# A hybrid attention and pooling decoder layer on eight cores: attention in 26 steps, 16-column back products, and a last group tile by tile

### What is the reference?

```python
h = x * (1 + sc1) + sh1
q, k, v, pool_in, ga, gb = split(h @ w_in)          # 768, 768, 768, 1024, 1024, 1024 columns
# A: 3 head groups (window, dilation) = (128,1), (512,4), (2048,16), 4 heads of 64 each,
#    softmax over the block of 128 keys and the block before it, with ALiBi;
#    the three groups are mixed by their softmax denominators
branch_a = att @ w_branch_att
# B: 4 channel groups of 256, windows w = 2, 4, 8, 16
pm = trailing_mean(u, w) - u
branch_b = (per_group(pm @ w_pool_group) * pool_scale) @ w_branch_pool
mixer = (sigmoid(ga) * branch_a + sigmoid(gb) * branch_b) @ w_out
x = layer_norm(ALPHA * x + g1 * mixer)
h2 = x * (1 + sc2) + sh2
ffn = (silu(h2 @ w_gate) * (h2 @ w_up)) @ w_down     # d_ff = 2816
out = layer_norm(ALPHA * x + g2 * ffn)
```

### What was edited?

Attention no longer runs phase by phase but in 26 steps across the six phases. A step does `out` for the two pairs of blocks of two steps before, then `scores` of two pairs, then the fill, with the softmax of a head (an addition on VectorE and an exponential on ScalarE) put between its units. The slots for probabilities grow from 6 to 8 for each head. All four pool projections and the bands of two pool groups lie in the last phase. The product with the block before has 16 columns in place of 128. The last of the three channel groups of the last half runs tile by tile: all of tile 0 first, then tile 1, whose down products, statistics and LayerNorm go in two parts of 256 columns. Its `w_gate` and `w_up` blocks are loaded into the tile `hT`.

```diff
-LAG = 2
-NPT = 6
+NPT = 8
...
-        def att_phase(ph, fill, vroll):
-            scores, out = att_parts(ph)
-            n = 8 + LAG
-            share = spread(fill, n)
-            for i in range(n):
-                if i < 8:
-                    scores(i)
-                for f in share[i]:
-                    f()
-                if i >= LAG:
-                    o = i - LAG
-                    out(o)
-                    if o >= 1 and vroll:
-                        vroll[o - 1]()
-            if vroll:
-                vroll[7]()
+        def att_all(fills):
+            parts = [att_parts(ph) for ph in range(6)]
+            vnext = {ph: v_units(ph // 2 + 1, ACT) for ph in (1, 3)}
+            for t in range(26):
+                fill = list(fills[t])
+                if t >= 2:
+                    po, so = divmod(t - 2, 4)
+                    for pr in (2 * so, 2 * so + 1):
+                        parts[po][1](pr)
+                    if po in vnext:
+                        ready = 8 if so == 3 else 2 * so + 1
+                        vu = vnext[po]
+                        fill += vu[:ready - (8 - len(vu))]
+                        del vu[:ready - (8 - len(vu))]
+                post = []
+                if t < 24:
+                    ph, sp = divmod(t, 4)
+                    for pr in (2 * sp, 2 * sp + 1):
+                        post += parts[ph][0](pr)
+                n = max(len(fill), 1)
+                for i in range(max(n, len(post))):
+                    if i < len(post):
+                        post[i]()
+                    if i < len(fill):
+                        fill[i]()
...
                         for s_ in range(4):
                             tau = 1 + 4 * tq + s_
...
+                            mm(s_ * 128, 128, tau, 2 if opening else 0, True, opening)
+                            if not opening:
+                                mm(s_ * 128, 16, tau - 1, 1, False, True)
+                        k.group(fns, reads=[aU[ui], r_bands], writes=[ps_reg[bk]])
...
+        def closing_group(b, t0, bg):
+            f0, f1 = FGROUPS[-1]
+            nf = f1 - f0
...
+            run([f1_unit(b, f0, fl, 0, st) for fl in range(nf)], bg, 1)
...
+                f2_unit(b, nf, m, 0, slots, False)()
+                stats_feed((b, 2, 0), m, 0, 512)
+            units = [f1_unit(b, f0, fl, 1, st) for fl in range(nf)]
...
+            run(units[2:], bg, 2)
+            for q in range(2):
+                c0 = 512 + 256 * q
+                for m in range(KC):
+                    f2_unit(b, nf, m, c0, slots, False, 256)()
+                    stats_feed((b, 2, 1 + q), m, c0, 256)
...
+            stats_flush()
+            ln_moments((b, 2, 2), 0, 256)
+            ln_rstd((b, 2, 2), 0, 256)
+            return bg + ln2_steps(b, t0, 768, 256, 0)
...
+            last = spread(pj[0] + pj[1] + bd[0] + pj[2] + bd[1] + pj[3], 6)
+            for i in range(4):
+                last[2 + i] = last[2 + i] + nu[2 * i:2 * i + 2]
+            att_all(fills + last)
...
-            run(pj[2] + bd[1] + pj[3] + bd[2] + bd[3], bg, 1)
+            run(bd[2] + bd[3], bg, 1)
```

More of the change, by code:

```diff
@@ L294, in actT_ap, with actT_regs @@
             return t4b(fl * 1024 + off, [[1, n]])
-        def actT_regs(fl, off):
-            return aT4.R((fl * 1024 + off) // 2, 256)
+        def actT_regs(fl, off, n=512):
+            return aT4.R((fl * 1024 + off) // 2, n // 2)
         def sg_ap(off, n, p0=0, np_=P):
@@ L328, in build_program @@
         tl_pg = Tl(k.sem("dpg"))
+        tl_h = [Tl(k.sem(f"dh{i}")) for i in range(8)]
         plan = []
@@ L364, in wv, with rw @@
         def wv(slot, kk, c0, n):
+            if slot >= NW:
+                return hT[:, slot - NW, kk * 256 + c0: kk * 256 + c0 + n]
             return wring[:, slot, kk * 256 + c0: kk * 256 + c0 + n]
+        def rw(slot):
+            return r_hT[slot - NW] if slot >= NW else [r_w[slot]]
         def sc(t, m, b):
@@ L596, in scores, with soft @@
                 k.group(fns, reads=qkr, writes=[ps_reg[sbk[0]], ps_reg[sbk[1]]])
-                for e_ in range(2):
+                def soft(e_):
                     h = g * 4 + 2 * hp + e_
@@ L720, in u, with mm @@
                         bk = new_bank()
+                        fns = []
+                        def mm(c0, n, tau, band, first, final):
+                            fns.append(lambda: nc.tensor.matmul(
+                                psum[bk][:, c0:c0 + n], u_t[:, ui, tau, cc * 128:(cc + 1) * 128], bands_t[:, pg_ * 3 + band, 0:n],
+                                start=first, stop=final))
                         for s_ in range(4):
                             tau = 1 + 4 * tq + s_
[L723 to L727, removed]
+                            opening = hf == 0 and tau == 1
+                            mm(s_ * 128, 128, tau, 2 if opening else 0, True, opening)
+                            if not opening:
+                                mm(s_ * 128, 16, tau - 1, 1, False, True)
+                        k.group(fns, reads=[aU[ui], r_bands], writes=[ps_reg[bk]])
                         regs = aT2.R(pc * 1024 + tq * 512, 512)
@@ L786, in build_program, with stats_feed @@
         stat = {}
-        def stats_feed(key, m, yoff):
-            yreg = aT1.R(yoff, 512)
-            ysrc = aT1.A(yoff, [[1, 512]])
+        def stats_feed(key, m, c0, w):
+            yoff = m * 1024 + c0
+            yreg = aT1.R(yoff, w)
+            ysrc = aT1.A(yoff, [[1, w]])
             i0 = 2 * (feed["n"] % 3)
             feed["n"] += 1
-            k.op(ACT, lambda: nc.scalar.copy(ybs_t[:, i0, :], ysrc), reads=yreg, writes=[r_ybs[i0]])
-            k.op(ACT, lambda: nc.scalar.activation(ybs_t[:, i0 + 1, :], ysrc, AF.Square), reads=yreg, writes=[r_ybs[i0 + 1]])
-            feed["q"].append((key, m, i0))
+            k.op(ACT, lambda: nc.scalar.copy(ybs_t[:, i0, 0:w], ysrc), reads=yreg, writes=[r_ybs[i0]])
+            k.op(ACT, lambda: nc.scalar.activation(ybs_t[:, i0 + 1, 0:w], ysrc, AF.Square), reads=yreg, writes=[r_ybs[i0 + 1]])
+            feed["q"].append((key, m, i0, w))
             while len(feed["q"]) > 2:
@@ L799, in stats_pe @@
         def stats_pe():
-            key, m, i0 = feed["q"].pop(0)
+            key, m, i0, w = feed["q"].pop(0)
             if m == 0:
@@ L804, in stats_pe @@
                 bk = stat[key][j]
-                k.group([lambda bk=bk, j=j: nc.tensor.matmul(psum[bk][:, :], onesm[:], ybs_t[:, i0 + j, :], start=(m == 0), stop=(m == KC - 1))],
+                k.group([lambda bk=bk, j=j: nc.tensor.matmul(psum[bk][:, 0:w], onesm[:], ybs_t[:, i0 + j, 0:w], start=(m == 0), stop=(m == KC - 1))],
                         reads=[r_ybs[i0 + j], r_ones], writes=[ps_reg[bk]])
@@ L810, in stats_flush, with ln_moments @@
                 stats_pe()
-        def ln_moments(key, tt):
+        def ln_moments(key, si, w=512):
             bm, bq = stat[key]
[L814 to L818, removed]
+            s1 = 2 + 2 * si
+            k.op(ACT, lambda: nc.scalar.copy(st_t[:, s1, 0:w], psum[bm][:, 0:w]), reads=[ps_reg[bm]], writes=[r_st[s1]])
+            k.op(ACT, lambda: nc.scalar.activation(st_t[:, 0, 0:w], psum[bm][:, 0:w], AF.Square), reads=[ps_reg[bm]], writes=[r_st[0]])
@@ L835, in ln_scale, with ln_center @@
[L835 to L839, removed]
+        def ln_center(m, c0, w, si):
+            yoff = m * 1024 + c0
+            yap, yreg = aT1.A(yoff, [[1, w]]), aT1.R(yoff, w)
+            k.op(DVE, lambda: nc.vector.tensor_tensor(yap, yap, st_t[:, 2 + 2 * si, 0:w], ALU.subtract),
+                 reads=yreg + [r_st[2 + 2 * si]], writes=yreg)
@@ L841, in ln1_chunk, with ln_scale @@
+        def ln_scale(m, c0, w, si):
+            yoff = m * 1024 + c0
+            yap, yreg = aT1.A(yoff, [[1, w]]), aT1.R(yoff, w)
+            k.op(DVE, lambda: nc.vector.tensor_tensor(yap, yap, st_t[:, 1 + 2 * si, 0:w], ALU.mult),
+                 reads=yreg + [r_st[1 + 2 * si]], writes=yreg)
         def ln1_chunk(b, m, tt):
-            ln_scale(m, tt)
+            ln_scale(m, tt * 512, 512, tt)
             yoff = m * 1024 + tt * 512
@@ L848, in ln1_steps @@
         def ln1_steps(b, tt):
-            cen = [lambda m=m: ln_center(m, tt) for m in range(KC)]
+            cen = [lambda m=m: ln_center(m, tt * 512, 512, tt) for m in range(KC)]
             fin = [lambda m=m: ln1_chunk(b, m, tt) for m in range(KC)]
@@ L866, in x1_chunks, with ln2_steps, fin @@
             return [mk(m) for m in range(KC)]
[L868 to L881, removed]
+        def ln2_steps(b, t0, c0, w, si):
+            def fin(m):
+                ln_scale(m, c0, w, si)
+                yoff = m * 1024 + c0
+                yap, yreg = aT1.A(yoff, [[1, w]]), aT1.R(yoff, w)
+                k.op(ACT, lambda: nc.scalar.activation(yap, yap, AF.Identity, bias=prm[:, 3, m:m + 1], scale=prm[:, 2, m:m + 1]),
+                     reads=yreg + [r_const], writes=yreg)
+                oi = oix[0]
```

(139 more changed lines are left out.)

17 lines of the change are left out of this document (7 added, 10 removed).

### What does the profiler show before the change?

How to read it: one execution, slowest core, us unless ns; L and a number is a source line. 1 busy time by engine, 2 the same in 40 slices (tenths; PEclk the granted TensorE clock), 3 DMA queues, 4 the chain that set the end, 5 groups by cost and what they waited for, 6 DMA issues and landing times.

```text
span 2016.1 us, 33562 instructions; the slowest of 8 cores (2013.8 to 2016.1 us)
## 1 busy us (share of the span) xinstructions
PE 1941.8 (96%) x11808; PEld 998.1 (50%) x11808; DVE 891.0 (44%) x1417; ACT 781.1 (39%) x1343; POOL 139.8 (7%) x268
## 2 busy tenths in 40 slices
PE   1999999999999999999999999999999999999995
PEld 0566654444446544444455566444444664444442
DVE  0446643552326435525265664354232553552326
ACT  0555532641026326410266553255101632651026
POOL 1110100000000000100000000000000000000000
PEclk9999999999999999999999999999999999999998
DMA  9965843444345635557451125344444473444432
GB/s 193 229 96 101 149 123 63 74 79 78 67 81 126 157 63 115 84 115 158 73 121 38 33 54 133 68 74 64 74 83 77 102 189 64 74 71 72 77 64 84
DMA packets 58962, 193.49 MB, mean 96 GB/s; under 512 B 6832, under 2 KB 6832, under 8 KB 57520
## 3 DMA queue, kind: packets, MB, share of 16 engines
q0 software_dynamic: 38016, 136.20, 40.7%
q1 hardware_dynamic: 20784, 55.14, 8.5%
HBM read 300.24 MB, written 18.87 MB: 158 GB/s over the span
## 4 chain that ended last, share of the span: by engine, by line
PE 95%; DMA 2%; DVE 1%; ACT 1%; issue 1%; POOL 0%; DVEq 0%; ACTq 0%; SPq 0%; POOLq 0%
PE ps L372 84%; PE ps L1024 4%; PE ps L805 3%; PE ps L621 2%; PE ps L594 1%; DMA T<-xT 1%; DMA wring<-w_ada 1%; DVE T L832 1%; DVE T L838 0%; PE ps L415 0%; DVE T L939 0%; ACT sg_t L985 0%; ACT u_t L507 0%; ACT hT L468 0%; POOL wring L189 0%
## 5 line engine op out<-in xcount | busy, mean ns | idle before, releaser
L372 PE MATMUL ps<-T,wring 128*128 128x512 bf16 x4864 | 1078.5, 379 | 4.2 <-ACT sg_t L985 4.2
L372 PEld LDWEIGHTS ps<-T,wring 128*128 128x128 bf16 x4864 | 475.7, 98 | 578.9 <-issue 6.7
L372 PE MATMUL ps<-hT,wring 128*128 128x512 bf16 x1792 | 413.9, 381 | 13.8 <-ACT hT L468 13.4
L985 ACT ACTIVATE sg_t<-ps 128x512 f32<-128x512 f32 x176 | 103.2, 596 | 553.3 <-PE ps L372 546.5
L986 DVE TENSOR_TENSOR T<-ps,sg_t 128x512 bf16<-128x512 f32 x176 | 120.2, 691 | 421.1 <-PE ps L372 379.7
L939 DVE SCALAR_TENSOR_TENSOR T<-ps,GA,T 128x512 f32<-128x512 f32 x256 | 192.1, 750 | 208.5 <-PE ps L372 206.4
L372 PEld LDWEIGHTS ps<-hT,wring 128*128 128x128 bf16 x1792 | 170.0, 98 | 219.2 <-issue 26.8
L372 PE MATMUL ps<-wring,hT 128*128 128x256 bf16 x1856 | 214.3, 273 | 2.1 <-ACT u_t L507 1.7
L372 PEld LDWEIGHTS ps<-wring,hT 128*128 128x128 bf16 x1856 | 184.3, 107 | 23.8 <-issue 2.9
L608 DVE TENSOR_TENSOR T<-ps,bias_t 128x256 f32<-128x256 f32 (+1 forms) x232 | 107.0, 499 | 61.7 <-PE ps L594 47.1
L613 ACT ACTIVATE T<-T 128x256 bf16<-128x256 f32 (+1 forms) x232 | 104.0, 478 | 69.8 <-DVE T L608 63.1
(11 more groups left out here) (80 smaller groups left out, 1072.0 us busy)
## 6 DMA issues: line engine op xcount, KB each, us to landing
wring<-w_gate POOLq DMA_DIRECT2D x44, 512.0 KB, 6.6
wring<-w_up POOLq DMA_DIRECT2D x44, 512.0 KB, 7.0
T<-xT SPq DMA_DIRECT2D x32, 512.0 KB, 9.5
wring<-w_down POOLq DMA_DIRECT2D x32, 512.0 KB, 7.2
outT<-T SPq DMA_DIRECT2D x64, 256.0 KB, 4.3
T<-xT SPq DMA_DIRECT2D x14, 1024.0 KB, 11.3
wring<-w_ada POOLq DMA_DIRECT2D x24, 512.0 KB, 8.8
wring<-w_pi POOLq DMA_DIRECT2D x16, 512.0 KB, 6.2
```

What stands on the lines that cost most here:

```text
L372: fns = [lambda lhsT=lhsT, rhs=rhs, i=i: nc.tensor.matmul(psum[bank][:, cols[0]:cols[1]], lhsT, rhs, start=(i == 0), stop=(i == n - 1)) fo ...
L985: k.op(ACT, lambda: nc.scalar.activation(sg_t[:, si, :], psum[bg][:, :], AF.Silu), reads=[ps_reg[bg]], writes=[r_sg[si]])
```

### How long did it take before?

| what | value |
| --- | --- |
| time, median of 3 | 2016.94 us (2016.87 to 2017.34) |
| profiled execution: its time, its span | 2017.5 us, 2016.1 us |
| spans of the 8 cores | 2013.8 to 2016.1 us |
| TensorE busy (products) | 1941.8 us, 96%, 11,808 products |
| TensorE weight loads busy | 998.1 us, 50% |
| VectorE, ScalarE, GpSimd busy | 891.0, 781.1, 139.8 us |
| HBM read, written | 300.24 MB, 18.87 MB |
| chain that ended last | TensorE 95%, DMA 2% |

### Did it help?

About level: a run takes 0.41% less time than it did.

The changed kernel takes 2009.0 us (median) where the kernel before takes 2017.2 us beside it: a ratio of 0.9959 with a 95% interval of 0.9945 to 0.9974. That is 8.2 us, and 28 were forecast; 2009.0 lies above the range. Some executions of every kernel here run several per cent longer, with a lower clock on one half of the chip, and the ratios leave them out.

A forecast was written before the change was run, and what follows sets the result against it. TensorE was taken to bound the kernel nearly everywhere, so gains had to come from cheaper TensorE work or the end. Attention 15, back products 7 and the end 6 summed to 28 us: 1989 us, range 1976 to 2004.

The forecast's parts named there:

- That TensorE bounds the kernel, and that cheaper TensorE work shows in the end: Whole kernel: TensorE busy 1941.8 of 2016.1 us, so a gain must come from cheaper TensorE work or the end.
- VectorE works in bursts now and may hold TensorE up here and there; I take 3 us back: Attention steps: deduction of 3 us from about 18 us for VectorE holding TensorE up, leaving 15.
- That a pause costs its own length: Last group: two pauses before its down products, charged about 1 us each, with no clock term.
- Fewer changes of shape in attention, 15 us net: Attention: fewer array shape changes at about 0.1 us save 0.3 to 0.5 us in each of 48 steps; 15 us net.
- The back products, 7 us: Bands: 240 products with the block before, at 16 columns, some 30 ns cheaper each; 7 us.
- The closing part, 6 us net: Last group and end: half-width chunks shorten the end; two pauses and dearer 256-column products pay; 6 us net.
- The gain at the tail: After the last product: 6.6 us less in centering and scaling, about 2 us less in the statistics ahead.
- The way to a slower kernel: 32 dilated-group steps: one 1.09 us VectorE addition open in each, 35 us more, 2024 us; slower overall 0.04.
- the three terms: Whole kernel: attention steps 15 us, back products 7 us, the end 6 us net; sum 28 us.

### Why was the prediction wrong?

The forecast was 1989 us, 28 less than before, and the kernel took 2009.0. The main cause is shown. The change puts four band units alone into one attention step of each sequence. They need little TensorE time and much of VectorE's, so TensorE stood still for more than 4 us in the course of that step, its clock fell from 2.4 to 1.2 GHz, and the projections behind the gap ran at half speed. With these bands put between projections and nothing else changed the kernel took 1998.4 us in place of 2009.0. The second cause is the same kind of thing in the closing part: below the gate and up products of the last tile ScalarE's logarithm of the LayerNorm, with its two table loads, sets a multiplication back by 2.7 us, and the LayerNorm's steps, two after each unit, close VectorE and ScalarE into a ring of 3.58 us, slower than TensorE's 3.45, that keeps the delay; a pause of 4.4 us follows, and again half the clock. With a slower pace of the LayerNorm there the kernel took 2004.0 us, and with both moves 1993.5. Of the 20 us between the forecast and the measurement 15.5 lie in these three places.

**That TensorE bounds the kernel, and that cheaper TensorE work shows in the end:** right for the kernel before, but it was carried over to an order of work in which it does not hold. The step that failed is "VectorE works in bursts now and may hold TensorE up here and there; I take 3 us back". The burst was seen, but it was priced over all steps at once; in the one step of each sequence that holds bands alone it cost 10.6 us with the clock (2009.0 less 1998.4). The diff shows that the units are dealt out four to a step and that the third step of the last phase gets bands only. Against some 2 us of bands, sums and scores on TensorE stand 2.2 us of additions, four bias additions of 0.4, two evacuations of 0.7 and two corrections of 0.2, and the next step needs the PSUM banks that they read. That sum could have been made ahead. (Two steps later bands stand alone again, but no scores and bias additions come with them, and TensorE waited only 0.1 us there.)

**That a pause costs its own length:** the price of a pause left out the clock. The granted clock was 0.50 for about 7 us at each of the three places, counting from the idle part. TensorE was busy for roughly 4, 6 and 5 us of these; if half of that is lost at half speed, it is some 7 us in all, an estimate that no run separates from the waits. The rest of the 15.5 us is waits that are gone with both moves. The kernel before lists a clock of 1.00 in all windows up to its last product, but its trace had a price to read. Behind the 13.4 us wait at its start sixteen 512-column products took 6.05 us, to 54.56, where the next sixteen took 3.45, to 61.50 (the windows list 1.00 there too, so the spacing of the products tells more than that column):

```profile
48.51 6.21 PE L372 MATMUL ps<-hT,wring 128*128 128x512 bf16 x16 [13.36 <-ACT hT L468]
...
58.05 3.62 PE L372 MATMUL ps<-hT,wring 128*128 128x512 bf16 x16
```

The change brings pauses into places where work follows them.

**Fewer changes of shape in attention, 15 us net:** right in kind. The forecast took 0.1 us for each change between the shapes in which the array is used, five fewer for two pairs of blocks with v. A step with two units of the projection of v became 0.63 us shorter, where 0.5 was forecast. With both moves made, attention put back into phases took 2004.4 us in place of 1993.5, so the steps with the pool work in them are worth 10.9 us; in the kernel as changed the pauses ate 10.6 us of such a gain. Waits of some 2 us remain in the attention of each sequence even with both moves, about as much as the missing 4 us, but no run shows that they are it.

**The back products, 7 us:** the product with the block before has 16 columns in place of 128. The single price was right (31 ns, forecast some 30), but the sum was taken as if all 240 lay on the path. With 128 columns put back into the kernel with both moves it took 1997.3 us in place of 1993.5, so they are worth 4 us, or 5 by the ratios to the kernel before; in the traces the first halves of the sequences give 1.9 us where 3.4 were due, so a part of them is covered by waits there. The Trainium skill, "TensorE: Matmul & The Clock Gate", section "Wait — 56ns, not 53.3ns?", says that products never start less than about 25 ns apart however few columns they have. The trace agrees: 16 full products at 56 ns and 16 short ones make 1.30 us if a short one takes 25 ns.

**The closing part, 6 us net:** wrong in sign by the traces, which show 298.8 us from the last product with the attention output to the end where it was 295.9. The gain at the tail came as forecast, 7.9 us against 8.6. The cost was mis-sized: two pauses before the down products, forecast at "about 1 us each", were 1.2 and 4.4 us, some 2.5 us (an estimate, as above) went to the clock, and one more pause of 1.25 us came behind a table load of ScalarE. With one LayerNorm step after each unit in place of two, the two pauses are 2.3 us together, near the forecast, and the closing part is worth 3 us (2007.2 without it, 2004.0 with it so mended).

**The way to a slower kernel** that the prediction named, one addition of VectorE left open in every step of the dilated groups, did not come: in the steps other than that with the bands the waits for VectorE are below 1 us or not there. VectorE's additions were part of what filled the one step that failed.

One small gain was not forecast: in the second half of each sequence the bands waited 1.4 us for evacuations before (0.32, 0.19 and 0.87 us in the first sequence), and the timeline after shows none there.

That the kernel with both moves, at 1993.5 us, comes within 4.5 us of the forecast is in part luck. Priced one by one, the three terms are 10.9, 4 to 5 and 3 us, 18 to 19 where 28 were forecast; the gain is 23.7 us because of others that were not, 2.8 us of them from the waits for evacuations (two sequences), the rest unexplained.

### What carries over to other kernels?

When work is dealt out in equal numbers of units, add up each step by engine, and not the average over the phase: units that are short on the bounding engine and long on another make a hole when they come together, and the remedy is to interleave them with long ones. A hole in TensorE is dearer than its length as soon as its clock falls, so count the work behind it at half speed. Background work that is put under a matmul stage in two engines with queues in order can close into a ring; sum one lap of it (here 3.58 us) against one unit of TensorE (3.45 us) before choosing its pace, and leave room in it: a lap that is no shorter than a unit never works off a delay (here 2.67 us) that something else has opened.

### What did the runs show of the hardware that was not expected?

The clock fell in the attention step although TensorE was not idle in one long piece: at about 240.6 us in the first sequence it had waited 0.35 and 0.77 us since 238 us, with short products between, and was some 0.3 us into a wait of 1.22 us. In the closing part it fell 2.7 us after the last product of the unit, in one piece of waiting (0.90 in the window from 1967 to 1968 us).

The change of function on ScalarE was cheaper than it might be. The Trainium skill, "ScalarE: Activation LUTs", section "What ACT_TABLE_LOAD costs", gives 1283 ns for the load and about 1380 ns more for a drain. In the closing part the load took 1.28 us, which agrees, but the instruction behind it started 0.01 us after its end (load from 1948.83 us, SiLU at 1950.12), and the instruction ahead of it had ended 0.02 us before it began; these rows show no drain.
